# Feed-forward gate and up blocks computed two at a time, over a ring of four PSUM banks

## The diff under test

The gate and up block of a tile are computed together, except in the first four blocks of a feed-forward part: for each chunk, the product with the gate's weights is followed by the one with the up's weights, in another bank. The pair waits for the weights of both blocks, and its two completions are signalled by its last two matmuls. In the feed-forward parts, down blocks included, the banks go round 3, 4, 0, 1, and a block waits for the evacuation of the block four before it; the mixers and the last eight down blocks keep banks 0 and 1. The other engines' code is as it was, but for the bank that they read.

```diff
--- before.py
+++ after.py
@@ -97,6 +97,26 @@
 
 
 BLOCKS = weight_blocks()
+FFN_BLOCKS = 2 * F // P + len(GROUPS) * KD
+
+
+def rings():
+
+
+
+    def four(count):
+        return [((3, 4, 0, 1)[i % 4], 4) for i in range(count)]
+
+    def two(count):
+        return [((0, 1)[i % 2], 2) for i in range(count)]
+
+    out = four(FFN_BLOCKS) + two(2 + PAIRS + KD) + four(2 * FFN_BLOCKS)
+    out += two(6 + 2 * HEADS + KD) + four(FFN_BLOCKS - KD) + two(KD)
+    assert len(out) == len(BLOCKS)
+    return out
+
+
+RING = rings()
 
 
 def loaded(n):
@@ -628,7 +648,7 @@
             def product(n, d=0):
 
                 dve.wait_ge(pe_done, n + 4 * d + FIRST + 1)
-                return bank[n % 2]
+                return bank[RING[n][0]]
 
             def added(first):
 
@@ -986,10 +1006,11 @@
 
                 k = BLOCKS[n][0]
                 c0, c1 = part or (0, k)
-                b = bank[n % 2]
+                at, lag = RING[n]
+                b = bank[at]
                 if c0 == 0:
                     pe.wait_ge(split_done, n + 4 * d + SLOTS + 1)
-                    pe.wait_ge(evac_done, n + 4 * d + FIRST - 1)
+                    pe.wait_ge(evac_done, n + 4 * d + FIRST + 1 - lag)
                 for c in range(c0, c1):
                     if ready is not None:
                         pe.wait_ge(ready, base + c + 1)
@@ -999,6 +1020,25 @@
                     last = t.matmul(b[:, :], wl, hi[:, c, :], start=False, stop=c == k - 1)
                 if c1 == k:
                     last.then_inc(pe_done, 1)
+
+            def pair_products(n, d, hi, lo):
+
+                k = BLOCKS[n][0]
+                banks = [bank[RING[n + e][0]] for e in range(2)]
+                pe.wait_ge(split_done, n + 1 + 4 * d + SLOTS + 1)
+                pe.wait_ge(evac_done, n + 1 + 4 * d + FIRST + 1 - RING[n + 1][1])
+                for c in range(k):
+                    for e in range(2):
+                        t.matmul(banks[e][:, :], w_hi[:, (n + e) % SLOTS, c, :], hi[:, c, :],
+                                 start=c == 0, stop=False)
+                    for e in range(2):
+                        t.matmul(banks[e][:, :], w_hi[:, (n + e) % SLOTS, c, :], lo[:, c, :],
+                                 start=False, stop=False)
+                    for e in range(2):
+                        last = t.matmul(banks[e][:, :], w_lo[:, (n + e) % SLOTS, c, :], hi[:, c, :],
+                                        start=False, stop=c == k - 1)
+                        if c == k - 1:
+                            last.then_inc(pe_done, 1)
 
             def sums(m, blocks, more=None):
 
@@ -1062,8 +1102,8 @@
                             normed(n, 2)
                             normed(n, 3)
                         else:
-                            for j in range(4):
-                                products(n + 4 * s + j, d, h_hi, h_lo)
+                            for j in range(0, 4, 2):
+                                pair_products(n + 4 * s + j, d, h_hi, h_lo)
                     repeat(pe, tiles // 2, up, first=gi == 0)
                     n = square(n + 2 * tiles, hid_ready, count["tiles"])
                     count["tiles"] += tiles
```

## The program it belongs to

```python
D_MODEL, SEQ, D_FF, FFN_RES = 1024, 512, 2816, 0.5
def swiglu_ffn(x, w_gate_up, w_down):
    g, u = jnp.split(x @ w_gate_up, 2, axis=-1)
    return (jax.nn.silu(g) * u) @ w_down
...
for layer in range(2):
    x = x + FFN_RES * swiglu_ffn(rms_norm(x, ffn1_norm[layer]), ffn1_w_gate_up[layer], ffn1_w_down[layer])
    x = x + mixer(rms_norm(x, mix_norm[layer]))
    x = x + FFN_RES * swiglu_ffn(rms_norm(x, ffn2_norm[layer]), ffn2_w_gate_up[layer], ffn2_w_down[layer])
return rms_norm(x, final_norm)
```

## The kernel as it stood

| what | value |
|---|---|
| median of three runs | 1886.46 us (1885.02 to 1888.33) |
| profiled execution | 1886.42 us, span 1884.6 us |
| PE busy | 1846.8 us, 98% of the span, 8617 matmuls |
| DVE, ACT, POOL busy | 963.0 us (51%), 624.6 us (33%), 173.2 us (9%) |
| matmuls of gate and up blocks, each of three lines | 1536, 392 ns mean at L997 |
| matmuls of down and mixer output blocks, each line | 832 |
| DMA | 30.0% of 16 engines on the weight queue |

### Profiler output for the unedited kernel

One profiled execution on the slowest core, in us unless ns is written; L12 is line 12 of the kernel. 1 busy time (PEld: TensorE's weight loads), 2 busy tenths in 40 slices (PEclk: granted clock), 3 DMA queues, 4 the chain that ended last, 5 costly groups with the idle time before them and its releaser, 6 DMA issues.

```text
span 1884.6 us, 23931 instructions
## 1 busy us (share of the span) xinstructions
PE 1846.8 (98%) x8617; PEld 1505.1 (80%) x8617; DVE 963.0 (51%) x1477; ACT 624.6 (33%) x1056; POOL 173.2 (9%) x141
## 2 busy tenths in 40 slices
PE   7999999999899999999999999999999999999998
PEld 5888888877788888888888888887666788888886
DVE  5444434589754434335543343466888544344344
ACT  5422222334444223223332232242555433222222
POOL 0100101022101001000110110101111011010010
PEclk9999999999999999999999999999999999999998
DMA  6333332321133333333333333230112233333321
GB/s 174 101 100 90 100 99 85 95 79 46 34 100 101 101 92 98 101 88 91 102 99 101 90 100 101 80 99 24 30 30 82 84 92 99 101 90 99 100 75 60
DMA packets 322539, 165.40 MB, mean 88 GB/s; under 512 B 12914, under 2 KB 321327, under 8 KB 322479
## 3 DMA queue, kind: packets, MB, share of 16 engines
q1 hardware_dynamic: 322128, 163.80, 30.0%
q10 hardware_dynamic: 350, 0.83, 0.1%
HBM read 162.50 MB, written 2.10 MB: 87 GB/s over the span
## 4 chain that ended last, share of the span: by engine, by line
PE 74%; issue 19%; DVE 5%; POOL 1%; DMA 0%; ACT 0%; POOLq 0%; DVEq 0%; SPq 0%; ACTq 0%
PE bank L997 22%; PE bank L999 22%; PE bank L998 22%; PE bank L1217 2%; PE bank L1198 2%; DVE work L799 2%; PE bank L1208 1%; POOL work L363 1%; DVE w_lo L621 1%; DVE work L852 1%; PE bank L1187 0%; DVE sm L839 0%; PE bank L1129 0%; DMA work<-x 0%; PE bank L1014 0%
## 5 line engine op out<-in xcount | busy, mean ns | idle before, releaser
L997 PE MATMUL bank<-h_hi,w_hi 128*128 128x512 f32 x1536 | 601.9, 392 | 3.3 <-DVE w_lo L621 1.7
L999 PE MATMUL bank<-h_hi,w_lo 128*128 128x512 f32 x1536 | 598.9, 390 | 0.0
L998 PE MATMUL bank<-h_lo,w_hi 128*128 128x512 f32 x1536 | 598.9, 390 | 0.0
L621 DVE TENSOR_TENSOR w_lo<-w_raw,w_hi 128x1024 fp32r<-128x1024 f32 (+2 forms) x336 | 401.7, 1196 | 308.0 <-ACT w_hi L430 304.4
L430 ACT ACTIVATE w_hi<-w_raw 128x1024 fp32r<-128x1024 f32 (+2 forms) x336 | 324.2, 971 | 300.8 <-PE bank L999 300.7
L997 PEld LDWEIGHTS bank<-h_hi,w_hi 128*128 128x128 f32 x1536 | 289.3, 188 | 63.7 <-issue 4.2
L999 PEld LDWEIGHTS bank<-h_hi,w_lo 128*128 128x128 f32 x1536 | 289.0, 188 | 60.5
L998 PEld LDWEIGHTS bank<-h_lo,w_hi 128*128 128x128 f32 x1536 | 289.3, 188 | 59.2
L997 PE MATMUL bank<-y_hi,w_hi 128*128 128x512 f32 x832 | 325.2, 391 | 1.2 <-DVE xT L692 1.2
L999 PE MATMUL bank<-y_hi,w_lo 128*128 128x512 f32 x832 | 323.8, 389 | 0.0
L998 PE MATMUL bank<-y_lo,w_hi 128*128 128x512 f32 x832 | 323.7, 389 | 0.0
(11 more groups left out here) (122 smaller groups left out, 1067.5 us busy)
## 6 DMA issues: line engine op xcount, KB each, us to landing
w_raw<-ffn_gu SPq DMA_DIRECT2D x176, 512.0 KB, 3.8
w_raw<-ffn_d SPq DMA_DIRECT2D x64, 512.0 KB, 3.6
w_raw<-ffn_d SPq DMA_DIRECT2D x32, 384.0 KB, 3.2
w_raw<-a_in SPq DMA_DIRECT2D x10, 512.0 KB, 4.0
w_raw<-a_out SPq DMA_DIRECT2D x8, 512.0 KB, 3.6
w_raw<-b_out SPq DMA_DIRECT2D x8, 512.0 KB, 3.6
w_raw<-b_in SPq DMA_DIRECT2D x5, 512.0 KB, 4.0
w_raw<-b_qup SPq DMA_DIRECT2D x16, 144.0 KB, 2.3
```

Of the source, the lines that this page charges most:

```text
L621: last = v.tensor_tensor(w_lo[:, sl, 0:k, 0:m], w_raw[:, sl, 0:k, 0:m], w_hi[:, sl, 0:k, 0:m].bitcast(F32), ALU.subtract)
L997: t.matmul(b[:, :], wh, hi[:, c, :], start=c == 0, stop=False)
L998: t.matmul(b[:, :], wh, lo[:, c, :], start=False, stop=False)
L999: last = t.matmul(b[:, :], wl, hi[:, c, :], start=False, stop=c == k - 1)
```

## Forecast, written ahead of the run

TensorE, busy 98% of the span, was taken to bound the kernel. Group-end stalls of 6.5 us per feed-forward part, 26 us in four, were never regained, with nothing from alternation: predicted 1911 us, range 1895 to 1919.

## Timing with the edit

Slower: a run takes 1.4% more time than it did.

The kernel after the change takes 1913.66 us (median of four runs, 1913.46 to 1914.32), against 1886.37 us before. The ratio is 1.0144, with a 95% interval from 1.0132 to 1.0157: slower by 27.3 us. The span of the profiled execution is 1912.5 us, 27.9 us longer than before.

The account below looks back on a forecast made before the run.

Parts of the forecast that it names:

- The alternation: Gate/up products on TensorE: alternating banks could buy only a shorter pitch than about 0.23 us; expected to bring nothing.
- one step between banks: Last gate/up product to first down product: already changes bank and takes the same 0.23 us (113.53 to 113.76).
- its rival: Paired products: alternating banks bring pitch from 0.227 to 0.213 us, saving 52 us, kernel near 1860 us; faster 0.12.
- the deeper ring: Ring of banks: can remove only TensorE's bank waits, under 2 us in all.
- the end of each group of gate and up blocks: Before the down blocks: paired, both stretches of other engines' work follow TensorE's last matmul; stalls of 26 us in four parts.
- the work behind the last pair: Group end: 4.41 + 2.08 = 6.5 us on the other engines after the last matmul.
- a stall of 1.7 us in a group of eight tiles: First down block: needs the last tile after 7 x 0.68 = 4.8 us, so TensorE stalls about 1.7 us.
- 3.1 us in one of six: First down block: needs the last tile after 5 x 0.68 = 3.4 us, so TensorE stalls 3.1 us.
- No stall inside the groups: Inside the loops: some 8.5 us of work with the next split, ready before the next pair ends 10.9 us later.

## Review

### Why the prediction was right

**The alternation buys nothing.** The prediction read this from one step between banks (0.23 us) and gave a shorter pitch of 0.213 us only as its rival; no run showed such a pitch. After, the paired products between 351.71 and 355.34 us start 0.227 us apart (16 products in 3.63 us), as single ones did before. With pairs everywhere but at the last tile of each group the kernel took 1884.0 us, against 1885.4 us before, and not some 44 us less (3,264 paired products at 13.5 ns). The Trainium skill, Perfetto Trace Analysis, section "Matmuls", wants independent groups to rotate over banks so that an evacuation overlaps the next group's matmuls. Two banks did nearly all of that already: TensorE had waited only once for the scaling of a gate block, 1.6 us near the start. The prediction put the worth of the deeper ring at less than 2 us, and this wait is gone after: the first group ended 1.4 us earlier. No run has the ring of four banks without pairs, so this small gain is read from the traces alone.

**The main cause is the end of each group of gate and up blocks.** There the first down block needs the last hidden tile. Before, the last gate block ended 5.4 us ahead of its up block, and its scaling, silu and the weight split behind them ran under it; paired, both end together and all of it comes after TensorE's last product. After, TensorE waits for the low part of the hidden tile 24 times, twice in each of 12 groups, where it had not waited at all; with the restarts this is 25.6 of the 27.3 us. With only these twelve last pairs left apart the whole loss was gone (1884.0 us); with only these twelve paired it was all there (1913.8 us, against 1913.7 us for the change). With the gate finished 1.13 us earlier in them it was 1897.5 us, and with VectorE's weight split moved behind the hidden tile, TensorE's order untouched, 1893.2 us.

**The size.** The prediction put the work behind the last pair at 6.5 us, with a stall of 1.7 us in a group of eight tiles and 3.1 us in one of six, 26 us in all. Measured are 6.39 us in a group of eight (112.36 to 118.75), stalls of 1.77 and 2.87 us, 25.6 us in all. The groups of six were overpriced by 0.2 us: the weight split in their chain is of a block of six chunks, 128x768 instead of 128x1024, and the chain is 6.13 us (355.31 to 361.44). The groups of eight came out close because two small errors nearly cancel, a chain 0.1 us too long against the 0.11 us of TensorE's last restart, which was left out.

**What it left out** is TensorE's clock. The kernel lost 27.3 us, 1.7 us more than the stalls themselves. In the profiled execution the clock fell to its lower level behind the stall at two of the four ends of a group of six, where products then started 0.43 us apart, some 1.5 us each. The kernel with only the twelve last pairs paired shows the same two stretches at the same two ends. Where the waits were gone (last pairs apart) or shorter (the gate finished 1.13 us earlier, or the weight split moved), no such stretch followed a group. With 1.4 us gained at the start, two such stretches fill the gap between 25.6 and 27.3 us (25.6 + 3.0 - 1.4 = 27.2). The predicted 1911 us is 1.5 us below the kernel before plus its own 26 us (1886.5 + 26 = 1912.5); the prediction does not say so, but that is about the worth it gave the deeper ring. What made the measured 1913.7 us higher than 1911 us is then the clock's 3.0 us, less 0.4 us by which the stalls were overpriced. The clock's part is read from single executions and was not tested by itself.

**No stall inside the groups.** The prediction held that 8.5 us of work fit into the 10.9 us of a pair. After, the idle time before the paired products is 0.0 us.

### What to carry to other kernels

Interleaving two blocks delays the first one's completion to the second one's end. Look for the place where a consumer of the last pair comes at once, price the work that used to run under the second block, and leave that one pair apart, or take everything that is not needed yet out of the chain. On the engine that sets the time, look first whether a change of bank shows any other pitch; here one step in the trace before already showed none, which is thin evidence by itself, and 3,840 paired products bore it out.

### What the runs showed of the hardware that was not expected

- A stall of some 3 us under two waits cost more than its length: the granted clock went from 1.00 to 0.81 in the stretch behind it, and products from 0.227 to 0.43 us apart, in two of four like places. Another such stretch came at 1333 us in the mixer B, where TensorE had idled before the change too and the clock had stayed at 1.00; it came in two of the four other kernels too, and why it came there and not in the rest is open. Against the kernel before it took some 0.7 us, and about as much came back in mixer A, where a stretch of lower clock was shorter.
- The first matmul after these waits is followed by the next one after 0.34 us instead of 0.23 us, with the granted clock at 1.00 (116.82 to 117.16, 118.81 to 119.15).
- Products of 512 columns start 0.227 us apart at a granted clock of 1.00, whether they add into the same bank as the one before (single blocks, 112.38 to 116.23: 17 steps in 3.85 us) or into another (16 paired products in 3.63 us).
